# Hybrid decoder step on eight cores: squares of the norms added in pairs on VectorE before the ones-matmul, one unit later

## The chip, the cores and the metric

The kernel runs on all eight cores of one Trainium2 chip (trn2). The cores form two dies, 0 to 3 and 4 to 7. Every core runs the same program on its own tokens. The metric is the device time of the slowest core in microseconds.

## The reference

Two layers of a hybrid decoder trunk, for a prompt group (4 sequences of 4096 tokens) and a sample group (128 sequences of 8 tokens), with D = 1024. What matters here are the RMS norms, four per layer: before and after the mixing part, before and after the MLP.

```python
def rms_norm(x, g):
    y = x * rsqrt(mean(x * x, axis=-1) + 1e-6)
    return y * g

h = rms_norm(x, g_pre1) * (1 + sc1) + sh1
proj = h @ w_in                        # b, c, xc, q, k, v, gates
...                                    # short convolution and windowed attention
mixed = (g_conv * y_conv + g_attn * y_attn) @ w_o
x = x + ga1 * rms_norm(mixed, g_post1)
h2 = rms_norm(x, g_pre2) * (1 + sc2) + sh2
ff = square(relu(h2 @ w_ff1)) @ w_ff2
x = x + ga2 * rms_norm(ff, g_post2)
```

## The kernel before, in words

**Tiles.** A core has 2304 tokens in six tiles t = 0 to 5 of 384 tokens (the very first norm also takes 128 earlier ones). Features lie on the partitions, in eight chunks c of 128, and tokens on the free axis. The tiles go in pairs: the even one is A (S = 0, buffers xA, regA, bigA, sqA), the odd one B (xB, regB, bigB, sqB). The outer loops are the three pairs g and in them the two layers l, so there are twelve (tile, layer) bodies. Tile 0 of layer 1 has 256 columns; tile 5 also holds the 128 sample tokens, for which VectorE does additional small operations. In the profile all buffers of PSUM are called pall.

**Units.** A unit is one output chunk of a projection: eight matmuls of 128x128 weights by 384 columns into one PSUM bank, out of a ring of six (`dense`, L612). Weights (wslot, ten slots) are brought by DMAs that GpSimd issues in order. For a pair and layer the units run k, v, q, gates of A, the same of B, the second gates, cg, xc, bg with attention woven in, brc and bra of A and w_o of A, then the rest of brc, bra and w_o of B, ff1 of A, ff1 of B, the second halves, ff2 of both. An ff2 output takes 32 matmuls in four quarters, each of which counts as a unit.

**The order.** `order()` (L229) writes one list of steps, and each engine's program walks it and does its own part of every step, in that order. `weave` puts fills (lists of small steps) behind units, spread evenly by `spread`; `post_fills` and `pre_fills` (L147) make the fills of one norm, and `with_ssq` (L205) puts the statistics of w_o and ff2 outputs behind the units that follow them.

**One norm.** The steps and who does them:

- `sq`: ScalarE squares chunk c of x into one of three slots of sqA or sqB (`squares`, L932). For post norms the square is made from PSUM as the unit ends (`scaled`, L910), with a scaled copy next to it (L912).
- `sum` (only where `added` says so): VectorE adds squares (`sums`, L1238 on, recorded at L1026) into the float accumulator acc: chunks 0 and 1, then 2, then 3 into the square buffer.
- `ssq`: TensorE multiplies a square buffer by ones_m (1/1024 everywhere, 128x128), which sums over partitions, accumulating in bank 6 or 7 (`ssq`, L800). The profile shows it as pall<-sqA,ones_m or pall<-sqB,ones_m, at L586 like all matmuls.
- `rstd`: ScalarE makes the inverse root with Ln (L941) and Exp (L952).
- `res` (post norms), four of them, each two chunks wide: VectorE multiplies by rstd and adds to x, two operations of 768 columns.
- `xr` and `hh` (pre norms): VectorE multiplies x by rstd into tmp, ScalarE scales and shifts it to bf16 in regA or regB (L967), which the next projection reads.

Before, post2 of both tiles and post1 of A are `added` in fours (two ones-matmuls per norm). All pre1 and pre2 norms, and post1 of B, have eight ones-matmuls, one per chunk. The slots of the squares are freed by `sq_free` (L533): three squares later ScalarE waits until the earlier one has been read, by the ones-matmul or by the add.

In a fill list of a post norm followed by a pre norm (`post_fills` with lag 1), the residual steps and the pre norm overlap, one fill behind one unit:

```python
    for i in range(4):
        f[a + 1 + i] += [("res", post, t, l, 2 * i)]
    if nxt is not None:
        for i, p in enumerate(pre_fills(*nxt)):
            f[a + 1 + lag + i] += p
```

The square of chunks 2i and 2i+1 needs the x of residual step i. Lag is 4 where the next norm is pre1 of tile A of the next pair, whose x comes ahead by DMA into a buffer of its own; for B of the next pair x comes ahead too, and lag is 1.

Of the kernel before, what the change touches and what calls it, by code (L numbers as in the profile page):

```python
# [11 lines left out]
ALU = mybir.AluOpType  # L12
# [3 lines left out]
NCH = 8  # L16
# [115 lines left out]
    return [first + i * (n_units - first) // n_fills for i in range(n_fills)]  # L132


def added(which, t):

    return which == "post2" or (which == "post1" and t % 2 == 0)


def statistic(which, t, l, c):  # L140
    if not added(which, t):
        return [("ssq", which, t, l, c)]
    out = [("sum", which, t, l, c)] if c % 4 else []
    return out + ([("ssq", which, t, l, c)] if c % 4 == 3 else [])


def pre_fills(t, l, pre):  # L147
    f = [[] for _ in range(13)]
    for i in range(4):
        a, b = 2 * i, 2 * i + 1  # L150
        f[i] += [("sq", pre, t, l, a), ("sq", pre, t, l, b)]
        f[i + 1] += statistic(pre, t, l, a) + statistic(pre, t, l, b)
        f[6 + i] += [("xr", pre, t, l, a), ("xr", pre, t, l, b)]
        f[7 + i] += [("hh", pre, t, l, a), ("hh", pre, t, l, b)]
    f[5] += [("rstd", pre, t, l)]
    return f[:11]


def post_fills(t, l, post, lag, nxt):
    f = [[] for _ in range(18)]  # L160
    last = statistic(post, t, l, 7)
    a = len(last) - 1
    for x in last[:-1]:
        f[0] += [x]
    f[a] += last[-1:] + [("rstd", post, t, l)]
# [5 lines that stand above are left out]
    return [x for x in f if x]  # L171
# [33 lines left out]
def with_ssq(units, which):  # L205

    out, due, later = [], [], []
    for u in units:
        out.append(u)
        if u[0] not in DENSE:  # L210
            continue
        out += later + [x for x in due if x[0] == "sum"]
        later = [x for x in due if x[0] == "ssq"]
        due = []
        if (u[0] == "wo" or (u[0] == "ff2" and u[4] == 3)) and u[3] < 7:
            due = statistic(which, u[1], u[2], u[3])
    return out + later + due
# [11 lines left out]
def order():  # L229
# [13 lines left out]
    first1 = [[("ada", 1, s)] for s in (4, 5, 6, 7, 0, 1, 2, 3)]  # L243
    later1 = [[("ada", 1, s)] for s in (8, 9, 10, 11, 16, 17, 18, 19, 12, 13, 14, 15, 20, 21, 22, 23)]
    fills_b = pre_fills(1, 0, "pre1")
    for g in range(NG):
        for l in range(DEPTH):
# [159 lines left out]
def emit(nc, counts):  # L407
    plan = Plan(order())
    steps = plan.steps
# [41 lines left out]
    def sb(name, shape, dt):  # L451
        return es.enter_context(nc.sbuf_tensor(name, list(shape), dt))
# [3 lines left out]
    def signal(name, step=1):  # L456
        s = Signal(es.enter_context(nc.semaphore(name)), name, step, None if counts is None else counts[name])
        signals[name] = s
        return s
# [32 lines left out]
    ones_m = sb("ones_m", [128, 128], BF16)  # L492
# [16 lines left out]
    def bank(i):  # L509
        return pall[:, i * 512:(i + 1) * 512]  # L510
# [4 lines left out]
    ps_full = signal("ps_full")  # L515
    a_evac, a_sq, a_rstd, a_hb, a_exp, a_rd, a_set = (signal(n) for n in ("a_evac", "a_sq", "a_rstd", "a_hb", "a_exp", "a_rd", "a_set"))
    v_evac, v_u, v_norm, v_hb, v_prob, v_rd, v_mlp, v_set, v_kv, v_sum = (signal(n) for n in ("v_evac", "v_u", "v_norm", "v_hb", "v_prob", "v_rd", "v_mlp", "v_set", "v_kv", "v_sum"))
# [15 lines left out]
    def sq_free(act, key):  # L533

        n = plan.sq[key]
        if n < NSQ:
            return
        which, t, l, c = plan.sq_at[key[1] % 2, n - NSQ]
        if (which, t, l) == FIRST:
            return  # L540
        if not added(which, t) or c % 4 == 3:
            act.wait_ge(ps_full, "ssq", which, t, l, c)
        else:
            act.wait_ge(v_sum, which, t, l, max(c, c // 4 * 4 + 1))

    def sq_view(key, lo):
        g = Geo(key[1], key[2])
        if key[:3] == FIRST:
            return sq0[:, key[3], 128 + lo:512]
        return sqb[g.S][:, plan.sq[key] % NSQ, lo:TW]  # L550

    def acc_view(key, lo):
        if key[:3] == FIRST:
            return acc0[:, 128 + lo:512]
        return acc[:, key[1] % 2, lo:TW]
# [11 lines left out]
    def lo_of(which, t, l):  # L567
        g = Geo(t, l)
        return g.lo_k if which == "pre1" else g.lo
# [11 lines left out]
    def tensor_program(pe):  # L581
# [3 lines left out]
        def mm(out, lhsT, rhs, start, stop, **kw):  # L585
            return e.matmul(out, lhsT=lhsT, rhs=rhs, start=start, stop=stop, **kw)  # L586

        def claim(b):
            if b in emptied:
                pe.wait_ge(emptied[b][0], *emptied[b][1])  # L590
# [209 lines left out]
        def ssq(s):  # L800
            _, which, t, l, c = s
            g = Geo(t, l)
            lo = lo_of(which, t, l)
            if c == (3 if added(which, t) else 0):
                claim(6 + g.S)
            if added(which, t):
                pe.wait_ge(v_sum, which, t, l, c)
            else:
                pe.wait_ge(a_sq, which, t, l, c)
            ps_full.done(mm(bank(6 + g.S)[:, g.off + lo:g.W], ones_m[:], sq_view(s[1:], lo), c == (3 if added(which, t) else 0), c == NCH - 1), s)  # L810
            if c == NCH - 1:
                emptied[6 + g.S] = (a_rstd, (which, t, l))

# [201 lines left out]
            n_tmp += 1  # L1015
    xr_seq = [s_[1:] for s_ in steps if s_[0] == "xr"]
    xr_no = {k_: i_ for i_, k_ in enumerate(xr_seq)}
    last_sums = [[s_[1:] for s_ in steps if s_[0] == "sum" and s_[4] % 4 == 1 and s_[2] % 2 == i_] for i_ in range(2)]
    cg_seq = [s_[1:] for s_ in steps if s_[0] == "cg"]
    cg_no = {k_: i_ for i_, k_ in enumerate(cg_seq)}  # L1020

    def vector_program(dve):
        e = dve.e

        def tt(out, a, b, op):
            return e.tensor_tensor(out=out, in0=a, in1=b, op=op)  # L1026
# [211 lines left out]
        def sums(s):  # L1238
            _, which, t, l, c = s
            lo = lo_of(which, t, l)  # L1240
            key = s[1:4]
            av = acc_view(s[1:], lo)
            dve.wait_ge(a_sq, which, t, l, c)
            if c % 4 == 1:
                n = last_sums[key[1] % 2].index(s[1:])
                if n:
                    dve.wait_ge(v_sum, *last_sums[key[1] % 2][n - 1][:3], last_sums[key[1] % 2][n - 1][3] + 2)
                v_sum.done(tt(av, sq_view(key + (c - 1,), lo), sq_view(s[1:], lo), ALU.add), s[1:])
            else:
                dve.wait_ge(v_sum, which, t, l, c - 1)  # L1250
                out = sq_view(s[1:], lo) if c % 4 == 3 else av
                v_sum.done(tt(out, av, sq_view(s[1:], lo), ALU.add), s[1:])
# [330 lines left out]
```

## Time and profile before

| what | value |
|---|---|
| median of 3 runs | 2451.08 us (2450.49 to 2486.7) |
| the profiled execution, device time | 2449.02 us |
| its span, slowest core (core 4) | 2447.5 us |
| spans of all cores | 2444.8 to 2447.5 us |
| TensorE matmul busy | 2349.2 us, 96% |
| VectorE, ScalarE busy | 958.7 us, 1037.0 us |
| mean granted clock of TensorE | 0.996 to 0.997 |

The profiled execution's own time is the span and some 1.5 us around it. Busy time of a matmul is modelled: each lasts some 0.33 us while the next begins half that later, so idle time before one begins only when the last one has ended. In a timeline row the first number is the start from the span's start, the second how long the merged row lasts, xN how many instructions it holds, and in brackets stands the idle time of the engine before it with what ended it.

### The profile page before, as it was taken

How to read it: one execution, taken by the hardware profiler on the slowest of the kernel's cores; microseconds unless marked ns; L12 is line 12 of the kernel's file. 1: busy time of each engine (PE TensorE's matmuls, PEld its weight loads, DVE VectorE, ACT ScalarE, POOL GpSimd, SP SyncE). 2: the span in 40 equal slices, each digit the busy share in tenths (PEclk: the TensorE clock that was granted, in tenths of full speed). 3: DMA queues.
4: the chain of work that ended last, by engine and by line, in shares of the span. 5: the costliest groups of instructions: out<-in, count | busy, mean ns of one | idle time of the engine just before them, and what ended most of it. 6: DMA issues, size and time to landing. Idle time of an engine off the chain costs nothing.

```text
span 2447.5 us, 43394 instructions; the slowest of 8 cores (2444.8 to 2447.5 us)
## 1 busy us (share of the span) xinstructions
PE 2349.2 (96%) x15780; PEld 1397.9 (57%) x15780; DVE 958.7 (39%) x1838; ACT 1037.0 (42%) x1982; POOL 246.8 (10%) x471
## 2 busy tenths in 40 slices
PE   3999999999999999999999999999999999999997
PEld 1555566665667655556565555655565655555564
DVE  1165531326531416542234552142656114365413
ACT  3543542544252645263264354254425326444421
POOL 1111011011111010010110001101001101001000
PEclk9999999999999999999999999999999999999999
DMA  9988578589877984465665666578446756646642
GB/s 172 158 139 135 91 119 138 89 134 161 150 116 117 201 152 79 65 99 101 101 100 87 125 104 104 84 169 166 75 75 101 121 81 100 110 81 99 101 81 75
DMA packets 79755, 278.58 MB, mean 114 GB/s; under 512 B 9600, under 2 KB 11904, under 8 KB 79360
## 3 DMA queue, kind: packets, MB, share of 16 engines
q0 software_dynamic: 67248, 244.38, 61.8%
q1 hardware_dynamic: 12304, 31.43, 4.6%
q8 instruction: 134, 2.20, 0.4%
q14 instruction: 69, 0.57, 0.1%
HBM read 510.42 MB, written 13.65 MB: 214 GB/s over the span
## 4 chain that ended last, share of the span: by engine, by line
PE 86%; DVE 4%; issue 3%; ACT 3%; DMA 3%; SPq 0%; POOL 0%; DVEq 0%; ACTq 0%; POOLq 0%
PE pall L586 86%; DMA wslot<-w_ada 1%; DVE bigB L1026 1%; DVE bigA L1026 1%; DMA xB<-xin 1%; ACT regB L967 1%; DMA wslot<-w_o 1%; DVE xB L1026 0%; DVE tmp L1026 0%; DVE regB L1026 0%; ACT regA L967 0%; DMA xA<-xin 0%; DVE xA L1026 0%; ACT sqB L932 0%; ACT pall L941 0%
## 5 line engine op out<-in xcount | busy, mean ns | idle before, releaser
L586 PE MATMUL pall<-regB,wslot 128*128 128x384 bf16 x3888 | 667.0, 326 | 4.6 <-ACT regB L967 3.9
L586 PE MATMUL pall<-regA,wslot 128*128 128x384 bf16 (+4 forms) x3888 | 639.4, 318 | 5.9 <-ACT regA L967 4.4
L586 PEld LDWEIGHTS pall<-regB,wslot 128*128 128x128 bf16 x3888 | 375.4, 98 | 257.6 <-issue 17.5
L586 PEld LDWEIGHTS pall<-regA,wslot 128*128 128x128 bf16 x3888 | 373.1, 98 | 233.9 <-issue 24.9
L586 PE MATMUL pall<-bigB,wslot 128*128 128x384 bf16 (+1 forms) x2752 | 458.1, 323 | 3.0 <-DVE bigB L1026 3.0
L586 PE MATMUL pall<-bigA,wslot 128*128 128x384 bf16 (+1 forms) x2688 | 426.9, 317 | 4.0 <-DVE bigA L1026 3.4
L586 PEld LDWEIGHTS pall<-bigB,wslot 128*128 128x128 bf16 (+1 forms) x2752 | 262.7, 98 | 176.4 <-issue 6.8
L586 PEld LDWEIGHTS pall<-bigA,wslot 128*128 128x128 bf16 x2688 | 261.7, 98 | 155.6 <-issue 6.8
L910 ACT ACTIVATE sqA<-pall 128x384 bf16<-128x384 f32 (+1 forms) x96 | 45.3, 472 | 376.8 <-PE pall L586 372.6
L1345 POOL DMA_DIRECT2D wslot<-w_ff x192 | 101.3, 528 | 921.6 <-PE pall L586 921.6
L899 ACT ACTIVATE bigB<-pall 128x384 bf16<-128x384 f32 x192 | 94.1, 490 | 157.3 <-PE pall L586 157.3
L1345 POOL DMA_DIRECT2D wslot<-w_in x150 | 79.3, 530 | 609.4 <-PE pall L586 609.4
L899 ACT ACTIVATE bigA<-pall 128x384 bf16<-128x384 f32 (+1 forms) x192 | 90.4, 471 | 96.6 <-PE pall L586 96.1
L1026 DVE TENSOR_TENSOR PT<-expS,E 128x1024 bf16<-128x1024 f32 (+1 forms) x107 | 126.2, 1182 | 12.5 <-ACT expS L976 12.4
L1026 DVE TENSOR_TENSOR bigA<-bigA 128x768 bf16<-128x768 bf16 (+1 forms) x120 | 60.5, 533 | 148.5 <-ACT bigA L899 145.7
L910 ACT ACTIVATE sqB<-pall 128x384 bf16<-128x384 f32 x96 | 47.4, 494 | 158.5 <-PE pall L586 158.5
L846 ACT ACTIVATE tmp<-pall 128x384 f32<-128x384 f32 (+2 forms) x96 | 46.0, 480 | 155.1 <-PE pall L586 154.6
L976 ACT ACTIVATE expS<-pall 128x1024 f32<-128x1024 f32 x105 | 107.1, 1020 | 0.3 <-issue 0.2
L1026 DVE TENSOR_TENSOR bigB<-bigB 128x768 bf16<-128x768 bf16 x120 | 65.2, 556 | 96.5 <-ACT bigB L899 93.7
L1026 DVE TENSOR_TENSOR bigA<-pall,bigA 128x384 bf16<-128x384 f32 (+1 forms) x144 | 76.8, 534 | 66.0 <-PE pall L586 54.6
L1026 DVE TENSOR_TENSOR regA<-pall,tmp 128x384 bf16<-128x384 f32 (+2 forms) x48 | 25.7, 535 | 194.3 <-PE pall L586 194.3
L1026 DVE TENSOR_TENSOR bigB<-pall,bigB 128x384 bf16<-128x384 f32 x144 | 78.4, 554 | 39.9 <-PE pall L586 38.7
(132 smaller groups left out, 1745.3 us busy)
## 6 DMA issues: line engine op xcount, KB each, us to landing
wslot<-w_ff POOLq DMA_DIRECT2D x192, 512.0 KB, 7.8
wslot<-w_in POOLq DMA_DIRECT2D x150, 512.0 KB, 10.5
wslot<-w_ada POOLq DMA_DIRECT2D x48, 512.0 KB, 11.1
wslot<-w_brc POOLq DMA_DIRECT2D x24, 512.0 KB, 6.7
wslot<-w_bra POOLq DMA_DIRECT2D x24, 512.0 KB, 6.5
wslot<-w_o POOLq DMA_DIRECT2D x24, 512.0 KB, 8.3
xA<-xin SPq DMA_DIRECT2D x12, 384.0 KB, 8.0
xB<-xin SPq DMA_DIRECT2D x12, 384.0 KB, 15.7
```

The costliest lines, as they stand in the source:

```text
L586: return e.matmul(out, lhsT=lhsT, rhs=rhs, start=start, stop=stop, **kw)
L846: return e.activation(out=out, in_=in_, func=AF.Copy, **kw)
L899: a_evac.done(e.activation(out=big[g.S][:, s[3], g.lo:TW], in_=mid, func=AF.Relu), (s,))
L910: a_sq.done(e.activation(out=sq_view(key, g.lo), in_=bank(b)[:, g.off + g.lo:g.W], func=AF.Square), key)
L967: a_hb.done(e.activation(out=hb[g.S][:, c, g.off + lo:g.off + g.P], in_=tmp_view(s[1:], lo, g.P), func=AF.Identity, scale=der[:, l, ka, c, ...
L976: a_exp.done(e.activation(out=expS[:, n % 2, :], in_=pair(plan.bank[s]), func=AF.Exp), key)
L1026: return e.tensor_tensor(out=out, in0=a, in1=b, op=op)
L1345: w_here[k % NW].done(e.dma_start(out=wslot[:, k % NW, :], in_=w_d[name][l, s]), (k,))
```

## The change

The adds of fours stay where they were: post2 of both tiles and post1 of A. All other norms (pre1 and pre2 of every tile and layer, post1 of B) now add in pairs: VectorE adds the square of an even chunk to that of the odd one behind it, in place of the second, in bf16, and one ones-matmul takes the pair. So these have four adds and four ones-matmuls instead of eight ones-matmuls. In `pre_fills` the add stands in the fill behind that of its squares, where the ones-matmuls were, and the ones-matmul one fill later. The last add and the last ones-matmul of post1 of B are steps of their own in `post_fills` (from `statistic`), so its `rstd` comes one fill later too. A slot of a square is free again after the add (even chunk) or the ones-matmul (odd chunk).

```diff
-def added(which, t):
-
-    return which == "post2" or (which == "post1" and t % 2 == 0)
+def fold(which, t):
+
+    return 4 if which == "post2" or (which == "post1" and t % 2 == 0) else 2
 
 
 def statistic(which, t, l, c):
-    if not added(which, t):
-        return [("ssq", which, t, l, c)]
-    out = [("sum", which, t, l, c)] if c % 4 else []
-    return out + ([("ssq", which, t, l, c)] if c % 4 == 3 else [])
+    n = fold(which, t)
+    out = [("sum", which, t, l, c)] if c % n else []
+    return out + ([("ssq", which, t, l, c)] if c % n == n - 1 else [])
...
         f[i] += [("sq", pre, t, l, a), ("sq", pre, t, l, b)]
-        f[i + 1] += statistic(pre, t, l, a) + statistic(pre, t, l, b)
+        f[i + 1] += [("sum", pre, t, l, b)]
+        f[i + 2] += [("ssq", pre, t, l, b)]
...
-        if not added(which, t) or c % 4 == 3:
+        n = fold(which, t)
+        if c % n == n - 1:
             act.wait_ge(ps_full, "ssq", which, t, l, c)
         else:
-            act.wait_ge(v_sum, which, t, l, max(c, c // 4 * 4 + 1))
+            act.wait_ge(v_sum, which, t, l, max(c, c // n * n + 1))
...
-            if added(which, t):
-                pe.wait_ge(v_sum, which, t, l, c)
-            else:
-                pe.wait_ge(a_sq, which, t, l, c)
+            pe.wait_ge(v_sum, which, t, l, c)
...
-            if c % 4 == 1:
+            if fold(which, t) == 2:
+                sq = sq_view(s[1:], lo)
+                v_sum.done(tt(sq, sq_view(key + (c - 1,), lo), sq, ALU.add), s[1:])
+            elif c % 4 == 1:
```

What the edit moves is seen in two places of the engines' order.

VectorE, in ff1 of tile 0, layer 0, before: bigB,rstdB is the multiply and bigB,xB the add of a residual step of tile 1, tmp the first operation of the normed chunks that follow.

```order
L1026 TENSOR_TENSOR bigB<-bigB,rstdB 128x768
L1026 TENSOR_TENSOR xB<-bigB,xB 128x768
L1026 TENSOR_TENSOR bigB<-bigB,rstdB 128x768
L1026 TENSOR_TENSOR xB<-bigB,xB 128x768
L1026 TENSOR_TENSOR bigB<-bigB,rstdB 128x768
L1026 TENSOR_TENSOR xB<-bigB,xB 128x768
L1026 TENSOR_TENSOR bigB<-bigB,rstdB 128x768
L1026 TENSOR_TENSOR xB<-bigB,xB 128x768
L1026 TENSOR_TENSOR tmp<-xB,rstdB 128x384 x8
```

And after the change, at the same place (sqB<-sqB is the add of a pair of squares; in the changed file the line of these operations is 1025):

```order
L1025 TENSOR_TENSOR bigB<-bigB,rstdB 128x768
L1025 TENSOR_TENSOR xB<-bigB,xB 128x768
L1025 TENSOR_TENSOR bigB<-bigB,rstdB 128x768
L1025 TENSOR_TENSOR xB<-bigB,xB 128x768
L1025 TENSOR_TENSOR bigB<-bigB,rstdB 128x768
L1025 TENSOR_TENSOR xB<-bigB,xB 128x768
L1025 TENSOR_TENSOR sqB<-sqB 128x384
L1025 TENSOR_TENSOR bigB<-bigB,rstdB 128x768
L1025 TENSOR_TENSOR xB<-bigB,xB 128x768
L1025 TENSOR_TENSOR sqB<-sqB 128x384 x3
L1025 TENSOR_TENSOR tmp<-xB,rstdB 128x384 x8
```

The first add stands behind the third residual step and the others behind the fourth.

TensorE, at the same place, before: regA,wslot are the units of ff1 of tile 0, eight to a unit; the first row is the last statistic of post1 of tile 1, the pairs are those of its pre2.

```order
L586 MATMUL pall<-sqB,ones_m 128x384
L586 MATMUL pall<-regA,wslot 128x384 x24
L586 MATMUL pall<-sqB,ones_m 128x384 x2
L586 MATMUL pall<-regA,wslot 128x384 x8
L586 MATMUL pall<-sqB,ones_m 128x384 x2
L586 MATMUL pall<-regA,wslot 128x384 x16
L586 MATMUL pall<-sqB,ones_m 128x384 x2
L586 MATMUL pall<-regA,wslot 128x384 x8
L586 MATMUL pall<-sqB,ones_m 128x384 x2
L586 MATMUL pall<-regA,wslot 128x384 x64
```

And after the change, from the last statistic of post1 of tile 1 on (the line of all matmuls is 587 there):

```order
L587 MATMUL pall<-sqB,ones_m 128x384
L587 MATMUL pall<-regA,wslot 128x384 x32
L587 MATMUL pall<-sqB,ones_m 128x384
L587 MATMUL pall<-regA,wslot 128x384 x8
L587 MATMUL pall<-sqB,ones_m 128x384
L587 MATMUL pall<-regA,wslot 128x384 x16
L587 MATMUL pall<-sqB,ones_m 128x384
L587 MATMUL pall<-regA,wslot 128x384 x8
L587 MATMUL pall<-sqB,ones_m 128x384
L587 MATMUL pall<-regA,wslot 128x384 x48
```

Four units instead of three lie between the post norm's last ones-matmul and the pre norm's first, and that last one of post1 stands behind unit 1 now where it stood behind unit 0.

VectorE, in bra of tile 1 beside post1 and pre2 of tile 0, after the change (bigB<-pall,bigB is the gating of a unit's output, bigB<-bigB the merge of two outputs; before, the same rows without those of sqA<-sqA):

```order
L1025 TENSOR_TENSOR bigA<-bigA,rstdA 128x768
L1025 TENSOR_TENSOR xA<-bigA,xA 128x768
L1025 TENSOR_TENSOR sqA<-sqA 128x384
L1025 TENSOR_TENSOR bigB<-pall,bigB 128x384 x2
L1025 TENSOR_TENSOR bigB<-bigB 128x768
L1025 TENSOR_TENSOR bigA<-bigA,rstdA 128x768
L1025 TENSOR_TENSOR xA<-bigA,xA 128x768
L1025 TENSOR_TENSOR sqA<-sqA 128x384
L1025 TENSOR_TENSOR bigB<-pall,bigB 128x384
L1025 TENSOR_TENSOR sqA<-sqA 128x384
L1025 TENSOR_TENSOR bigB<-pall,bigB 128x384
L1025 TENSOR_TENSOR bigB<-bigB 128x768
```

The first two rows are the third residual step; each add is a row that gating and merging now stand behind.

## Rows read from the trace of the kernel before

**Rows 1.** The page: DMA by slices, and the chain that ended last.

```profile
DMA  9988578589877984465665666578446756646642
...
PE 86%; DVE 4%; issue 3%; ACT 3%; DMA 3%; SPq 0%; POOL 0%; DVEq 0%; ACTq 0%; POOLq 0%
```

**Rows 2.** Groups by line: name, shapes, count | busy us, mean ns | idle us before, releasers.

```profile
L586 PE MATMUL pall<-sqB,ones_m 128*128 128x384 bf16 x156 | 46.8, 327 | 19.1 <-ACT sqB L932 13.9 <-DVE sqB L1026 2.0 <-ACT sqB L910 0.7
...
L586 PE MATMUL pall<-sqA,ones_m 128*128 128x384 bf16 (+1 forms) x112 | 32.1, 319 | 8.7 <-ACT sqA L932 6.6 <-DVE sqA L1026 0.2
...
L1026 DVE TENSOR_TENSOR bigA<-bigA 128x768 bf16<-128x768 bf16 x100 | 52.6, 555 | 125.3 <-ACT bigA L899 122.8 <-DVE bigA L1026 0.5
...
L1026 DVE TENSOR_TENSOR acc<-sqA 128x384 f32<-128x384 bf16 x20 | 11.2, 559 | 121.3 <-ACT sqA L910 121.3
...
L1026 DVE TENSOR_TENSOR bigA<-bigA 128x512 bf16<-128x512 bf16 x20 | 7.9, 422 | 23.3 <-ACT bigA L899 22.8
```

**Rows 3.** Timeline of TensorE, ff1 of tile 0, layer 0.

```profile
295.08 0.32 PE L586 MATMUL pall<-sqB,ones_m 128*128 128x384 bf16 x1
295.24 4.06 PE L586 MATMUL pall<-regA,wslot 128*128 128x384 bf16 x24
299.76 0.73 PE L586 MATMUL pall<-sqB,ones_m 128*128 128x384 bf16 x2 [0.46 <-ACT sqB L932]
...
306.82 10.56 PE L586 MATMUL pall<-regA,wslot 128*128 128x384 bf16 x64
```

**Rows 4.** Timeline of VectorE, same place.

```profile
296.98 0.96 DVE L1026 TENSOR_TENSOR bigB<-bigB,rstdB 128x768 f32<-128x768 f32 x1 [4.40 <-ACT rstdB L952]
...
302.78 0.95 DVE L1026 TENSOR_TENSOR bigB<-bigB,rstdB 128x768 f32<-128x768 f32 x1
```

**Rows 5.** Timeline, bra and w_o of tile 1, layer 0.

```profile
269.69 0.49 PE L586 MATMUL pall<-sqA,ones_m 128*128 128x384 bf16 x2
...
274.38 1.01 DVE L1026 TENSOR_TENSOR bigB<-pall,bigB 128x384 bf16<-128x384 f32 x2
...
277.90 1.02 DVE L1026 TENSOR_TENSOR bigB<-pall,bigB 128x384 bf16<-128x384 f32 x2
...
279.32 2.44 PE L586 MATMUL pall<-bigB,wslot 128*128 128x384 bf16 x14
...
281.55 0.56 DVE L1026 TENSOR_TENSOR bigB<-bigB 128x768 bf16<-128x768 bf16 x1
...
282.26 0.97 PE L586 MATMUL pall<-bigB,wslot 128*128 128x384 bf16 x5 [0.50 <-DVE bigB L1026]
```

**Rows 6.** Timeline, ff2 of tile 1, layer 0.

```profile
448.81 4.06 PE L586 MATMUL pall<-bigB,wslot 128*128 128x384 bf16 x24
...
450.38 0.96 DVE L1026 TENSOR_TENSOR regA<-regA,rstdA 128x768 f32<-128x768 f32 x1 [2.80 <-ACT rstdA L952]
...
460.52 2.76 PE L586 MATMUL pall<-bigB,wslot 128*128 128x384 bf16 x16
```

**Rows 7.** Timeline, q and gates of tile 2, layer 1.

```profile
1232.67 5.36 PE L586 MATMUL pall<-regA,wslot 128*128 128x384 bf16 x32
...
1235.54 0.96 DVE L1026 TENSOR_TENSOR regB<-regB,rstdB 128x768 f32<-128x768 f32 x1 [3.76 <-ACT rstdB L952]
...
1245.42 4.87 PE L586 MATMUL pall<-regA,wslot 128*128 128x384 bf16 x29
```

**Rows 8.** Timeline of TensorE: q5 of tile 0, layer 0; later a stop.

```profile
67.73 7.47 PE L586 MATMUL pall<-regA,wslot 128*128 128x384 bf16 x45
...
478.08 0.73 PE L586 MATMUL pall<-sqB,ones_m 128*128 128x384 bf16 x2 [1.99 <-ACT sqB L932]
```

**Rows 9.** Windows, core 4: us, busy by engine, PEclk, DMA share, GB/s.

```profile
479.90:483.20 3.30, 3.19 (x14) 2.12 (x15) 3.00 (x4) 1.97 (x5) 0.00 (x0) 0.50 0.00 0
```

**Rows 10.** Windows, core 1, same columns.

```profile
51.20:54.60 3.40, 3.19 (x11) 1.50 (x12) 0.00 (x0) 2.04 (x5) 0.00 (x0) 0.52 0.98 207
```

**Rows 11.** Windows, core 5, same columns.

```profile
64.80:67.80 3.00, 3.00 (x11) 1.42 (x10) 0.00 (x0) 0.44 (x1) 0.00 (x0) 0.51 0.98 229
```

More of the change, by code:

```diff
@@ L803, in ssq @@
             lo = lo_of(which, t, l)
-            if c == (3 if added(which, t) else 0):
+            first = c == fold(which, t) - 1
+            if first:
                 claim(6 + g.S)
-            if added(which, t):
-                pe.wait_ge(v_sum, which, t, l, c)
-            else:
-                pe.wait_ge(a_sq, which, t, l, c)
-            ps_full.done(mm(bank(6 + g.S)[:, g.off + lo:g.W], ones_m[:], sq_view(s[1:], lo), c == (3 if added(which, t) else 0), c == NCH - 1), s)
+            pe.wait_ge(v_sum, which, t, l, c)
+            ps_full.done(mm(bank(6 + g.S)[:, g.off + lo:g.W], ones_m[:], sq_view(s[1:], lo), first, c == NCH - 1), s)
             if c == NCH - 1:
@@ L1017, in emit @@
     xr_no = {k_: i_ for i_, k_ in enumerate(xr_seq)}
-    last_sums = [[s_[1:] for s_ in steps if s_[0] == "sum" and s_[4] % 4 == 1 and s_[2] % 2 == i_] for i_ in range(2)]
+    last_sums = [[s_[1:] for s_ in steps if s_[0] == "sum" and fold(s_[1], s_[2]) == 4 and s_[4] % 4 == 1 and s_[2] % 2 == i_] for i_ in range(2)]
     cg_seq = [s_[1:] for s_ in steps if s_[0] == "cg"]
```

## The prediction

> **What bounds the kernel now.** I read the page first. Matmuls are 86% of the chain that ended last [rows 1]: whatever is taken out of TensorE's stream counts, if the stream does not wait instead. So I next asked who feeds it at the places the change touches. The ones-matmuls (line 586, out of sqA and sqB) number 156 + 112 after the eight of the start, and TensorE sat idle 19.1 + 8.7 us before them, mostly for ScalarE's squares [rows 2]. Then the timelines of single places, since a norm is a chain: statistic, Ln and Exp, four residual steps on VectorE, squares, ones-matmuls, next norm. Two facts carry the rest. A matmul of 384 columns passes every 0.162 us: 64 in 10.56 us, the last one's own 0.33 taken off [rows 3]. Eight are a unit, 1.30 us. A residual step (multiply and add, 768 wide) takes VectorE 1.93 us: from 296.98 to 302.78 it does three [rows 4]. During a residual run VectorE is slower than TensorE's units, and it takes its work in program order.
>
> **The change, part by part.** *Removed:* 12 pre1 and 12 pre2 norms and six post1 norms of the second tile go from eight ones-matmuls to four, 120 in all. Four stand at the start, where TensorE waits for DMA anyway. At 0.162 us, 116 are worth 18.8 us at most.
>
> *Added:* 120 adds of bf16, 384 wide. Before has none of that form. All-bf16 operations take 422 ns at 512 wide and 555 at 768 [rows 2], a slope of 0.52 ns per element, so 384 wide should take 0.355 us. The bounds are 0.28 (behind another operation, as starts overlap) and 0.56, the mixed add of 384 [rows 2]. I take 0.355. The sum is 43 us of VectorE time, nearly all where it has room. Their cost is their place.
>
> *Moved:* in `pre_fills` the squares of chunks 2i and 2i+1 stay at fill i, the add goes to i+1 and the matmul to i+2. In the same fills stand the residual steps, one per fill, each ahead of the norm's work. The first add is therefore queued behind the third residual step, and the second behind the fourth, as the order of VectorE shows. Before, the first ones-matmul needed one residual step and a square (2.78 us from 296.98 to 299.76 [rows 3, 4]). Now it needs three steps and an add. With R the start of the first residual step, it can go at R + 5.80 + 0.355 + 0.15 = R + 6.31 (0.15 is what lies between an operation's end and a waiting matmul, as from the merge at 281.55, 0.56 long, to 282.26 [rows 5]). The second pair's: its step runs from R + 6.08 and takes 1.94, so R + 8.53. It is one unit later on TensorE, but three residual steps are worth 4.5 units.
>
> *In ff1 of the first tile* (6 places), counted from 295.08. Before, R is 1.90 later [rows 3, 4], and unit 11 ends at 306.82 + 4 x 1.30, 16.94 after 295.08 [rows 3]. Now the last statistic of post1 stands one unit later: R = 1.30 + 1.90 = 3.20. TensorE finishes units 2 to 5 at 6.66 and waits to 9.51, 2.85 us; 0.34 for the matmul after a stop, unit 6, at 11.15; waits to 11.73; then five more units and two ones-matmuls, 18.89. Loss 1.95 each. With 256 columns it is 1.7, with the last tile's sample work on VectorE some 2.2: 11.9 us.
>
> *In brc and bra of the second tile* (6). VectorE also drains these units. The third residual step ends where the 274.38 row starts [rows 5], so the add ends at 274.74 and the matmul goes at 274.89, where TensorE is ready from 269.69 + 2.60 = 272.3. Bra 4 ends at 276.53. The fourth step ends at 278.18 (0.28 later than the row at 277.90), the second add at 278.54, the matmul goes at 278.69. Bra 5, 6, 7 and one ones-matmul end at 283.09. Before, bra 7 ended at 280.62 (eight matmuls from 279.32) and w_o could pass its sixth matmul at 282.26, 1.64 later, after gate and merge [rows 5]. The same 1.64 gives 284.73, loss 2.47. The five others come out at 2.1 to 2.5: 14.5 us. In w_o behind it ScalarE (squares, copies, normed chunks) is the limit, so the four matmuls saved there bring nothing; two adds in VectorE's way may cost 0.1 each, 0.6 us.
>
> *In ff2* (3, layer 0). TensorE reaches the first matmul 4 units after 448.81, at 454.01; R is 450.38 [rows 6], so it waits to 456.69, then to 458.91, and starts the unit after the last ones-matmul at 463.47 where it was 460.52 + 1.30 = 461.82. Loss 1.65, 1.64 and 1.07: 4.4 us. Two more places of this kind (layer 1) have residual and norm four fills apart: no stall, four matmuls and two short waits less, 1.0 saved each.
>
> *In k, v, q* (3 + 2). Units q0 to q4 end at 1232.67 + 6.50 = 1239.17; R is 1235.54 [rows 7], the matmul goes at 1241.85 and gate 0 starts near 1247.14 instead of 1245.42. Losses 1.7, 1.6, and 0.5 where before had already stopped and lost its clock. Two places with x loaded ahead did not wait for residuals at all and now do, through VectorE's queue: 2.4 and 2.3. Together 8.5 us.
>
> *Start.* The second tile's first norm waits for x by DMA. With the statistic one unit later q5 could start 2.1 us before its 67.73 [rows 8], by the stops that go. But the DMA engines are full for the first two slices of the page [rows 1], and the weights for the next units share them, so I take 1.5 gained.
>
> Sum of waits: 11.9 + 14.5 + 0.6 + 4.4 + 8.5 - 2.0 - 1.5 = 36.4 us lost.
>
> *Clock.* All matmuls above are at 2.4 GHz. Before has a few stops as long as the new ones. Behind the one that ends at 478.08 (1.99 us idle [rows 8], little work after it) core 4 shows a granted clock of 0.50, the 1.2 GHz level, for the 3.3 us from 479.9 [rows 9], and each other core has a stretch below 1 there too. Of the stops of the start, one (near 54) cost core 1 its clock (0.52 [rows 10]) and one (near 67) cost three cores of eight (core 5: 0.51 [rows 11]). That is 12 of 24. A low stretch under a full stream costs half its length, 1.65 us. The new stops, 2.4 to 2.9 us and twice over 4, number 20. In bra the low stretch mostly falls into the second stop and costs 0.3; in the 14 others I take two in three, as the new stops are longer than the 1.99: 14 x 0.67 x 1.65 + 6 x 0.3 = 17.3 us. Bounds: 0 and 20 x 1.65 = 33.
> The Trainium skill speaks against the change here: TensorE: Matmul & The Clock Gate, section HAM oscillation — how this bites in real kernels, says that a wait which recurs in every round of a loop can bring the clock down in each round and is paid again each time. By that rule all twenty places would pay, and the sum would be the upper bound; the start's rows, where half the stops cost nothing, speak for less.
>
> Total 53.7 us. The profiled execution took 2449.0 us (span 2447.5). It gives 2503; the median of the runs shown lies 2.1 higher, so 2505 us. About 2% is what a measurement of this kernel can tell from no change; that line is at 2500.
>
> **Rivals.**
> *The clock holds.* Stalls as worked out, no low stretches: 2451 + 36 = 2487 us. For it: near 54 seven cores of eight kept their clock.
> *Every new stop costs the clock*, as in the sentence on the skill, but from rows: 36 + 33 over 2451, 2520 us. For it: at 480 all eight cores fell.
> *Half absorbed.* The waits hide behind what TensorE would wait for later anyway (normed chunks, merges), or VectorE's queue is shorter than I read: 18 us, 2469. Against it: after the residuals the critical chain goes through TensorE alone.
> *The gain that is asked for.* Were the first add free to go when its squares are there, as it would be with residual steps under a unit long, the unit of delay would cover it: 18.8 us of matmuls and some 20 of the 27.8 us idle before ones-matmuls go, 2451 - 39 = 2412. It decides at one residual step under 1.30 us; rows 4 say 1.93. So this ends faster, but against the rows.
>
> **How the numbers follow.** Forecast 0.45, clock holds 0.25, every stop 0.15, half absorbed 0.10, gain 0.05. The first reaches from 2492 to 2514 for adds of 0.28 to 0.56 us (two adds lie in each of 20 chains, so some 6 us up) and for one low stretch in two or in all but a few. Four fifths of it are over 2500. Slower by over 2%: 0.36 + 0.15 and a little of the clock-holds case, 0.53. Within 2%: 0.45. Faster: 0.02, the gain only if it is larger than worked out. Range 2476 to 2520: it leaves out the gain, most of half absorbed and half of every stop.
>
> **What would show it.** In ff1 of (tile 0, layer 0) TensorE idle 2.5 to 2.9 us before a ones-matmul, released by VectorE's add of sqB, and a second, shorter one after the next unit; VectorE's add right behind the third residual step; in bra two stops of 2 to 2.5 us; idle before ones-matmuls near 80 us in all instead of 27.8; the new add at 0.36 us; granted clocks of 0.5 for about 3.3 us at some ten places of each core. Wrong would be: ones-matmuls without idle before them, adds ahead of the residual steps, or time lost elsewhere (weights by DMA, banks).

## The result, and the profile of the changed kernel

The changed kernel takes 2506.33 us (median of 4 runs, 2505.21 to 2507.22) against 2450.82 us beside it: ratio 1.0226, 95% interval 1.0214 to 1.0238, so 55 us more. In this study some executions were disturbed by a slower state of the chip; every ratio below leaves them out, and where a ratio is turned into us it is taken times 2451 us.

The page of the changed kernel, slowest core (core 7): TensorE's busy time and the chain that ended last.

```profile
PE 2349.3 (94%) x15660; PEld 1396.4 (56%) x15660; DVE 996.6 (40%) x1958; ACT 1042.0 (42%) x1982; POOL 246.8 (10%) x471
...
PE 83%; DVE 6%; issue 5%; ACT 3%; DMA 3%; DVEq 0%; POOL 0%; SPq 0%; ACTq 0%; POOLq 0%
```

Matmuls fell from 86% of the chain [rows 1] to 83%, and VectorE rose from 4% to 6%. The groups by line say where it came in: count | busy us, mean ns | idle us before, releasers.

```profile
L587 PE MATMUL pall<-sqB,ones_m 128*128 128x384 bf16 x84 | 28.5, 341 | 49.0 <-DVE sqB L1025 48.9
...
L587 PE MATMUL pall<-sqA,ones_m 128*128 128x384 bf16 x60 | 20.4, 340 | 30.3 <-DVE sqA L1025 30.2
...
L587 PE MATMUL pall<-sqA,ones_m 128*128 128x256 bf16 x8 | 2.2, 271 | 2.6 <-DVE sqA L1025 2.6
...
L1025 DVE TENSOR_TENSOR sqB<-sqB 128x384 bf16<-128x384 bf16 x72 | 25.5, 355 | 63.5 <-ACT sqB L931 48.8 <-ACT sqB L909 14.5 <-issue 0.2
```

There are 152 matmuls with ones where there were 268 [rows 2], 18.8 us less at 0.162 us each. But TensorE stands 49.0 + 30.3 + 2.6 = 81.9 us ahead of them where it stood 27.8, and nearly all of it ends with VectorE's add, which before did not exist. The add itself takes 355 ns.

The stop in ff1 of the first tile, layer 0, on TensorE and then on VectorE:

```profile
302.77 2.44 PE L587 MATMUL pall<-regA,wslot 128*128 128x384 bf16 x14
308.29 0.32 PE L587 MATMUL pall<-sqB,ones_m 128*128 128x384 bf16 x1 [3.08 <-DVE sqB L1025]
308.52 1.46 PE L587 MATMUL pall<-regA,wslot 128*128 128x384 bf16 x8
310.49 0.32 PE L587 MATMUL pall<-sqB,ones_m 128*128 128x384 bf16 x1 [0.51 <-DVE sqB L1025]
```

```profile
303.93 0.95 DVE L1025 TENSOR_TENSOR bigB<-bigB,rstdB 128x768 f32<-128x768 f32 x1
304.98 0.96 DVE L1025 TENSOR_TENSOR xB<-bigB,xB 128x768 f32<-128x768 f32 x1
305.86 0.95 DVE L1025 TENSOR_TENSOR bigB<-bigB,rstdB 128x768 f32<-128x768 f32 x1
306.91 0.96 DVE L1025 TENSOR_TENSOR xB<-bigB,xB 128x768 f32<-128x768 f32 x1
307.79 0.35 DVE L1025 TENSOR_TENSOR sqB<-sqB 128x384 bf16<-128x384 bf16 x1
308.06 0.95 DVE L1025 TENSOR_TENSOR bigB<-bigB,rstdB 128x768 f32<-128x768 f32 x1
```

These rows and the next ones are core 7's. The add starts as the third residual step ends, is done at 308.14, and the matmul goes 0.15 us later. The stop here was 0.46 us before [rows 3] and is 3.08 us now. In brc and bra of the second tile the same happens twice in a row:

```profile
274.44 0.32 PE L587 MATMUL pall<-sqA,ones_m 128*128 128x384 bf16 x1 [2.43 <-DVE sqA L1025]
274.60 1.46 PE L587 MATMUL pall<-bigB,wslot 128*128 128x384 bf16 x8
278.23 0.32 PE L587 MATMUL pall<-sqA,ones_m 128*128 128x384 bf16 x1 [2.17 <-DVE sqA L1025]
278.40 4.44 PE L587 MATMUL pall<-bigB,wslot 128*128 128x384 bf16 x16
```

The last row shows the second loss: 16 matmuls take 4.44 us where at full clock they take 2.76 [rows 6]. The windows behind the two stops (us, busy by engine, granted clock, DMA share, GB/s):

```profile
277.60:279.20 1.60, 0.97 (x6) 0.65 (x7) 1.31 (x4) 1.01 (x2) 0.00 (x0) 1.00 1.07 202
279.20:283.20 4.00, 4.00 (x17) 1.94 (x15) 1.37 (x3) 0.55 (x2) 0.53 (x1) 0.57 0.34 38
283.20:284.80 1.60, 1.60 (x12) 0.95 (x11) 0.96 (x3) 0.24 (x1) 0.00 (x0) 1.00 0.93 179
```

The granted clock is 1.00 before, 0.57 over 4 us (the 1.2 GHz level for most of them), and 1.00 again. Read through the whole span in windows of 0.8 us, core 4 has 17 places with such a clock, 75 us in all, where before had the one near 480 [rows 9] (the kernel's last 11 to 14 us, low in both, left aside).

### The profile page after: what moved, and what is told of

It is laid out like the page before. It is cut to its first block, busy times and chain, and to the rows that moved or that the text cites. A ratio compares the mean times of both kernels' runs of the same rounds, so it can differ in the third digit from the quotient of the medians.

```text
span 2504.9 us, 43326 instructions; the slowest of 8 cores (2497.1 to 2504.9 us)
## 1 busy us (share of the span) xinstructions
PE 2349.3 (94%) x15660; PEld 1396.4 (56%) x15660; DVE 996.6 (40%) x1958; ACT 1042.0 (42%) x1982; POOL 246.8 (10%) x471
## 4 chain that ended last, share of the span: by engine, by line
PE 83%; DVE 6%; issue 5%; ACT 3%; DMA 3%; DVEq 0%; POOL 0%; SPq 0%; ACTq 0%; POOLq 0%
PE pall L587 83%; DVE bigB L1025 2%; DMA wslot<-w_in 2%; DVE bigA L1025 1%; DMA wslot<-w_ada 1%; DVE regB L1025 1%; ACT regB L966 1%; DVE regA L1025 1%; ACT regA L966 1%; DVE tmp L1025 0%; DVE sqB L1025 0%; ACT bigB L911 0%; ACT pall L940 0%; DMA xA<-xin 0%; DVE xB L1025 0%
## 5 line engine op out<-in xcount | busy, mean ns | idle before, releaser
L587 PE MATMUL pall<-regA,wslot 128*128 128x384 bf16 (+4 forms) x3888 | 652.8, 323 | 9.2 <-DMA wslot<-w_in 5.4
L587 PEld LDWEIGHTS pall<-regA,wslot 128*128 128x128 bf16 x3888 | 378.6, 99 | 244.9 <-issue 39.0
L587 PE MATMUL pall<-bigB,wslot 128*128 128x384 bf16 (+1 forms) x2752 | 467.7, 328 | 2.1 <-DVE bigB L1025 2.1
## 6 DMA issues: line engine op xcount, KB each, us to landing
xB<-xin SPq DMA_DIRECT2D x12, 384.0 KB, 15.5
```

## The experiments

T1 is the theory of the prediction: the adds stand behind residual steps in VectorE's queue, TensorE stops, and its clock falls behind the stops. Against it stood VectorE's load as such, the unit of delay, and the clock as the main part. Every ratio is to the kernel before on the same chip; runs 1 to 4 shared one chip, 5 to 8 a second, 9 and 10 a third. Where a shift between two kernels is given, it is the start of the same matmul in both traces, compared.

**1. The add at the head of its unit.** In `post_fills`, of the changed kernel:

```diff
-            f[a + 1 + lag + i] += p
+            f[a + 1 + lag + i] = [x for x in p if x[0] == "sum"] + f[a + 1 + lag + i] + [x for x in p if x[0] != "sum"]
```

> The changed kernel, but with each pair's add put at the head of its unit, ahead of the residual step that it stood behind on VectorE. Nothing else differs: as many adds, as many matmuls with ones, in the same units on TensorE. Theory T1 (the loss is made by where the add stands in VectorE's queue, and by the clock that falls after these stops): the first matmul with ones no longer waits for the third residual step, the stops of 2 to 3 us ahead of the matmuls with ones shrink to under 1 us, their idle time falls from 82 us to 15 to 30 us, few stretches at half clock are left, and the time is about 2450 us (2440 to 2460), like before. Rival T2 (VectorE's added work, or the sum that comes a unit later, makes the loss): the time stays at 2500 to 2510 us. Rival T3 (the clock falls whatever the stops are): about 2470.

Measured: 2461.63 us, ratio 1.0037 (1.0022 to 1.0051), 9 us over before. As many adds, as many matmuls with ones, in the same units of TensorE, and 46 of the 55 us are gone. So the place of the adds, with the same load and the same delay, makes these 46. The groups by line of this run:

```profile
L587 PE MATMUL pall<-sqB,ones_m 128*128 128x384 bf16 x84 | 27.5, 327 | 33.8 <-DVE sqB L1025 33.7
...
L587 PE MATMUL pall<-sqA,ones_m 128*128 128x384 bf16 x60 | 19.5, 325 | 18.6 <-DVE sqA L1025 18.5
```

The time lies just above the range expected, and the idle time did not fall to 15 to 30 us, but with the 1.4 us of the narrow ones to 53.8. The first stops did go (in bra of core 4 from 2.42 to 0.50, in ff1 from 3.07 to 1.15), while the second one in bra stayed at 2.1 to 2.2 in five of six places: there the second add still stands behind a residual step, two evictions and a merge of bra. Core 4:

```profile
277.45 0.48 PE L587 MATMUL pall<-sqA,ones_m 128*128 128x384 bf16 x1 [2.18 <-DVE sqA L1025]
```

Seven low stretches are left on core 4, four of them behind that second stop. Two more follow stops of 2.71 and 2.40 us in k, v, q (at 482 and 689), so there too a stop is left. Of what core 4 still loses against before, 12 us, all but the small change lies in brc, bra and w_o of the second tile.

**2 and 3. The pre-norms alone, the second tile's post-norm alone.** Run 2 is the changed kernel and run 3 the kernel before, with this `fold` (and the matmul waiting for ScalarE's square where the fold is 1):

```diff
 def fold(which, t):
-    return 4 if which == "post2" or (which == "post1" and t % 2 == 0) else 2
+    if which == "post1" and t % 2:            # run 2
+        return 1
+    return 4 if which in ("post1", "post2") else 2
...
+    if which in ("pre1", "pre2"):             # run 3
+        return 1
+    return 4 if which == "post2" or t % 2 == 0 else 2
```

> The changed kernel with the second tile's post-norm of w_o back to eight matmuls with ones, so only the pre-norms are paired. T1: nearly the whole loss stays, 2500 to 2508 us, since the stops stand ahead of the pre-norms' matmuls. A rival in which the later statistic of the second tile's w_o makes a sizeable part of the loss expects 2485 to 2495.

Measured: 2503.69 us, ratio 1.0207 (1.0191 to 1.0223). With the pre-norms alone paired, 51 of the 55 us are there.

> The kernel before with only the second tile's post-norm of w_o paired; the pre-norms have eight matmuls with ones each, one unit after their squares. T1: no stop is added, 2449 to 2454 us. The rival of the later statistic expects 2460 or more.

Measured: 2457.6 and 2460.0 us, where before took 2451.3 to 2453.4 on the same chip. There is no interval for it, but neither is in the range expected (2449 to 2454), and the second reaches the rival's: pairing the post-norm saves 24 matmuls (3.9 us) and ends some 6 us later. Its trace shows it in w_o of the last tile, core 4, TensorE and then VectorE:

```profile
2259.71 0.32 PE L588 MATMUL pall<-sqB,ones_m 128*128 128x384 bf16 x1 [0.46 <-DVE sqB L1029]
...
2263.57 0.32 PE L588 MATMUL pall<-sqB,ones_m 128*128 128x384 bf16 x1 [0.94 <-DVE sqB L1029]
...
2267.10 0.32 PE L588 MATMUL pall<-sqB,ones_m 128*128 128x384 bf16 x1 [0.56 <-DVE sqB L1029]
```

```profile
2261.14 1.02 DVE L1029 TENSOR_TENSOR tmp<-xA,rstdA 128x384 f32<-128x384 f32 x2
2262.86 0.29 DVE L1029 TENSOR_TENSOR bigB<-pall,der 128x128 f32<-128x128 f32 x1 [0.70 <-ACT bigB L915]
2263.07 0.35 DVE L1029 TENSOR_TENSOR sqB<-sqB 128x384 bf16<-128x384 bf16 x1
```

The add stands behind the last tile's sample work, which waits for ScalarE's copy. The same queue, another neighbour. The two places of the last tile cost about 3 us each on cores 1 and 4 (a low stretch behind the second one on core 4 left aside). Some 2 us of each come in w_o; the last 0.6 and 1.0 come only where ff1 of the last tile waits for its normed chunks, as the norm ends later. That part is what the rival of the later statistic said, at these two places. The other four places are within 1 us of before.

**4. The delay, with a fourth square buffer.** The kernel before, no add, the second tiles' pre-norms a unit later, and a fourth buffer for that tile's squares:

```diff
-NSQ = 3
+NSQ = (3, 4)
...
-        f[i + 1] += statistic(pre, t, l, a) + statistic(pre, t, l, b)
+        f[i + 1 + t % 2] += statistic(pre, t, l, a) + statistic(pre, t, l, b)
```

(`NSQ` is indexed by the tile's parity where it is used.)

> The kernel before with no add at all, but the second tiles' eight pre-norm matmuls with ones a unit later (with a fourth square buffer for that tile, so that ScalarE's squares do not wait for them). T1: the unit's delay by itself does no harm and takes away most of the 19 us that TensorE stands ahead of matmuls with ones that read the second tile's squares, so 2430 to 2445 us. The rival in which the later unit makes a part of the loss (a later inverse root of the mean square) expects 2455 to 2480.

Measured: 2442.49 us, ratio 0.9956 (0.9940 to 0.9972). This is faster than both kernels: the unit of delay and the fourth buffer together are worth 11 us. What either gives alone was not tried. The group of the second tile, 19.1 us before [rows 2]:

```profile
L586 PE MATMUL pall<-sqB,ones_m 128*128 128x384 bf16 x156 | 43.9, 326 | 11.3 <-ACT sqB L932 7.2 <-DVE sqB L1026 2.0 <-ACT sqB L910 0.7
```

So the delay of these norms is no part of the loss, and no cost of the later inverse root shows here.

**5. TensorE kept busy in its stops.** The changed kernel, with idle matmuls ahead of the wait in `ssq` (how many at each place is in the expectation):

```diff
+            free = 0 if g.S == 0 else 384
+            for _ in range(warm_up(which, t, l, c)):
+                mm(bank(6 + g.S)[:, free:free + 128], ones_m[:], ones_m[:], first, first)
             pe.wait_ge(v_sum, which, t, l, c)
```

> The changed kernel with idle matmuls (ones by ones, 128 columns wide, into unused columns of the statistics' bank, read by nobody) filling the stops: 40 ahead of the first matmul with ones of each pre-norm (70 at the two places with stops of 4.3 to 4.6 us, 16 at the one of 1.0 us, none where there was no stop or a transfer made it), and 32 ahead of the second one in the first tile's pre-norm in bra. They take nothing off the waits, only TensorE is not idle in them. The clock theory: the stops' ends stay where they were, the 17 to 20 stretches of 3.4 us at half clock on each core vanish but for two or three, and the time falls by 12 to 25 us to 2482 to 2494 us. If the low clock costs nothing by itself (its stretches lie where TensorE would wait anyway), the time stays at 2500 to 2510 us.

Measured: 2487.81 and 2489.75 us, ratio 1.0151 (1.0127 to 1.0176). The place in bra on core 4, in the changed kernel:

```profile
272.17 0.32 PE L587 MATMUL pall<-sqA,ones_m 128*128 128x384 bf16 x1 [2.42 <-DVE sqA L1025]
272.33 2.58 PE L587 MATMUL pall<-bigB,wslot 128*128 128x384 bf16 x8
275.96 0.48 PE L587 MATMUL pall<-sqA,ones_m 128*128 128x384 bf16 x1 [1.05 <-DVE sqA L1025]
276.23 4.30 PE L587 MATMUL pall<-bigB,wslot 128*128 128x384 bf16 x16
280.37 0.33 PE L587 MATMUL pall<-sqA,ones_m 128*128 128x384 bf16 x1
```

and here, the same core and view:

```profile
275.48 0.32 PE L595 MATMUL pall<-sqA,ones_m 128*128 128x384 bf16 x1 [0.21 <-DVE sqA L1036]
275.64 1.46 PE L595 MATMUL pall<-bigB,wslot 128*128 128x384 bf16 x8
276.94 1.95 PE L595 MATMUL pall<-ones_m 128*128 128x128 bf16 x32
279.28 0.32 PE L595 MATMUL pall<-sqA,ones_m 128*128 128x384 bf16 x1 [0.39 <-DVE sqA L1036]
279.44 2.76 PE L595 MATMUL pall<-bigB,wslot 128*128 128x384 bf16 x16
282.04 0.33 PE L595 MATMUL pall<-sqA,ones_m 128*128 128x384 bf16 x1
```

From the first to the second matmul with ones it is 3.79 us in the one and 3.80 in the other: VectorE sets that, and a clock at half changes nothing. From the second to the third it is 4.41 against 2.76. So a low stretch is free as far as the next stop covers it, and costs 1.65 us where the stream is full. Past the start, core 4 has no low stretch left before the kernel's end. On core 4 the idle matmuls end before the add does at nearly every place, so they take little or nothing off TensorE themselves. In ratios the clock is 1.0226 - 1.0151 = 0.0075, 18 us of the 55. With both intervals it is 12 to 25. The other 37 us are waits.

**6. Every add twice.**

```diff
-                v_sum.done(tt(sq, sq_view(key + (c - 1,), lo), sq, ALU.add), s[1:])
+                v_sum.done(tt(sq, sq_view(key + (c - 1,), lo), sq, ALU.add), ("one",) + s[1:])
+                dve.wait_ge(v_sum, "one", *s[1:])
+                v_sum.done(tt(sq, sq, sq, ALU.max), s[1:])
```

> The changed kernel with every pair's add followed by a second operation of the same shape (the larger of the sum with itself, in place), for which the matmul with ones waits. VectorE has 0.35 to 0.45 us more at each of 72 pairs, 25 to 32 us in all. T1 (only what stands ahead of a stop's end counts): the end of each of the 20 or so long stops comes 0.35 to 0.45 us later, and the second one in bra again, so +8 to +14 us: 2514 to 2521 us. If VectorE's load were what makes the loss: +25 us or more. If the adds were hidden: 2506 us.

Measured: 2535.46 us, ratio 1.0339 (1.0319 to 1.0360), 28 us over the changed kernel. The expectation's count was wrong: there are 120 pairs, not 72, and at 0.46 us for the second operation (a merged row of two lasts 0.81 us, one 0.35) VectorE has 55 us more. With the count put right, T1 gives about 12 us (the 20 long stops and the six second ones in bra, at 0.46 us), and the load paid in full gives 55. The 28 us lie between, and by the bound that the expectation set for load (25 us or more) T1 missed. The long stops did grow by some 0.5 us, in bra of core 4 from 2.42 to 2.90:

```profile
275.28 0.32 PE L587 MATMUL pall<-sqA,ones_m 128*128 128x384 bf16 x1 [2.90 <-DVE sqA L1025]
275.44 1.46 PE L587 MATMUL pall<-bigB,wslot 128*128 128x384 bf16 x8
279.54 0.32 PE L587 MATMUL pall<-sqA,ones_m 128*128 128x384 bf16 x1 [2.64 <-DVE sqA L1025]
```

The second stop there grew from 1.05 to 2.64, but that is mostly TensorE's own pace: the eight matmuls between take 1.46 us here and 2.58 at the low clock of the changed kernel, and from stop to stop it is 4.26 us against 3.79. Against the changed kernel, brc, bra and w_o of the second tile lose 9 to 11 us more (cores 4 and 7), ff1 6 to 10, ff2 and k, v, q 5 to 9. So the sentence that only the long stops count is wrong: operations put into VectorE's queue behind them are paid too, in part. How much of that is load and how much place, this run does not tell.

**7. No add in the pre-norms.** This kernel leaves out half of the squares of every pre-norm but the first, so its outputs are wrong and only its time is of use.

```diff
-        f[i + 1] += [("sum", pre, t, l, b)]
...
-            pe.wait_ge(v_sum, which, t, l, c)
+            if which in ("pre1", "pre2") and (which, t, l) != FIRST:
+                pe.wait_ge(a_sq, which, t, l, c)
+            else:
+                pe.wait_ge(v_sum, which, t, l, c)
```

> The changed kernel without the adds of the pre-norms: the matmul with ones takes the second square of each pair alone, a unit later, so the statistic lacks half of its squares; the second tile's post-norm keeps its pairs. This has the 72 or so fewer matmuls with ones (about 12 us) and the unit of delay, and no wait for VectorE. T1: no stops of 2 to 3 us, nearly full clock, and a time under before's by the 12 us and by most of the 18 us that before stands ahead of these matmuls: 2420 to 2435 us. If the unit's delay makes a part of the loss, the time stays above 2453 us.

Measured: 2432.48 us, ratio 0.9918 (0.9894 to 0.9942). That is 20 us under before, in the range. The 116 fewer matmuls with ones (not 72) are worth 18.8 us, and TensorE's idle time ahead of the rest is 21.3 + 6.2 = 27.5 us, as much as before:

```profile
L588 PE MATMUL pall<-sqB,ones_m 128*128 128x384 bf16 x84 | 27.3, 326 | 21.3 <-ACT sqB L935 12.3 <-DVE sqB L1029 8.8
...
L588 PE MATMUL pall<-sqA,ones_m 128*128 128x384 bf16 x60 | 19.5, 325 | 6.2 <-ACT sqA L935 5.9 <-DVE sqA L1029 0.2
```

Of it 8.8 us now end with an add of the post-norm, which is still paired (2.0 before). So this is what the edit had to give, if the adds of the pre-norms cost nothing. It is more than run 4 gives, and in every run with these adds they took more than it.

**8. Without the unit of delay.**

```diff
-        f[i + 2] += [("ssq", pre, t, l, b)]
+        f[i + 1] += [("ssq", pre, t, l, b)]
```

> The changed kernel with each pair's matmul with ones in the same unit as its add, a unit earlier than in the change. T1: the sums are ready at the same moments, TensorE has one unit less (1.3 us, 8 matmuls of 384 columns) to do ahead of each first one, so the 20 or so long stops grow by about 1.3 us each and the time rises by 15 to 30 us to 2520 to 2536 us. A theory in which the unit's delay is a cost expects less than 2506 us.

Measured: 2604.50 us, ratio 1.0623 (1.0604 to 1.0641): 98 us over the changed kernel, not 15 to 30. The sign is T1's, the size is not. On core 4 the six places in ff1 cost 1 to 2.5 us each, those in ff2 and k, v, q 1 to 3, as expected. The six in bra cost 9 to 11. VectorE there, and TensorE beside it:

```profile
274.61 0.35 DVE L1025 TENSOR_TENSOR sqA<-sqA 128x384 bf16<-128x384 bf16 x1
278.26 0.56 DVE L1025 TENSOR_TENSOR bigB<-pall,bigB 128x384 bf16<-128x384 f32 x1 [3.29 <-PE pall L587]
280.82 0.56 DVE L1025 TENSOR_TENSOR bigB<-pall,bigB 128x384 bf16<-128x384 f32 x1 [2.00 <-PE pall L587]
...
283.89 0.35 DVE L1025 TENSOR_TENSOR sqA<-sqA 128x384 bf16<-128x384 bf16 x1
```

```profile
275.11 0.48 PE L587 MATMUL pall<-sqA,ones_m 128*128 128x384 bf16 x1 [5.04 <-DVE sqA L1025]
...
284.38 0.48 PE L587 MATMUL pall<-sqA,ones_m 128*128 128x384 bf16 x1 [3.67 <-DVE sqA L1025]
```

The next pair's add is queued behind evictions of bra's next units, which TensorE computes only after the matmul with ones (the rows wait 3.29 and 2.00 us for TensorE). So each engine stands while the other works, and the two run in turn: 9.3 us from stop to stop. Here the unit of delay is what lets them overlap.

**9. The pairs added on GpSimd.** The adds go into GpSimd's queue, between its issues of weights (the line of the add alone is shown):

```diff
-                v_sum.done(tt(sq, sq_view(key + (c - 1,), lo), sq, ALU.add), s[1:])
+                p_sum.done(e.tensor_tensor(out=sq, in0=sq_view((which, t, l, c - 1), lo), in1=sq, op=ALU.add), st[1:])
```

> The changed kernel with the adds of two squares on GpSimd, which otherwise only issues the weights' transfers, instead of VectorE (its queue has the transfers and the adds in the order of the program; the first tile's post-norm and all of post2 keep their sums on VectorE). The add then waits for its squares alone and not for residual steps. T1: if an add of 128x384 takes GpSimd under some 1.5 us, the stops of 2 to 5 us and the low clock go, and the time is like that of the run without adds: 2425 to 2445 us, under before's. If GpSimd's add takes 3 us or more, or slows VectorE's operations beside it, or holds back the transfers behind it: 2460 us or more.

Measured: 2476.53 and 2479.74 us, ratio 1.0114 (1.0084 to 1.0143). It is 27 us better than the changed kernel and 28 worse than before, so the hope of 2425 to 2445 fell, though the add is short of the 1.5 us set as its condition. The groups by line (GpSimd's add, then two of VectorE):

```profile
L1360 POOL TENSOR_TENSOR sqB<-sqB 128x384 bf16<-128x384 bf16 x72 | 79.7, 1108 | 141.3 <-ACT sqB L932 128.8 <-ACT sqB L910 12.3
```

```profile
L1026 DVE TENSOR_TENSOR bigB<-bigB,rstdB 128x768 f32<-128x768 f32 x24 | 27.8, 1160 | 26.6 <-ACT rstdB L952 26.6
...
L1026 DVE TENSOR_TENSOR xB<-bigB,xB 128x768 f32<-128x768 f32 x24 | 26.6, 1110 | 2.5
```

The add takes 1.1 us instead of 0.36 (the profile's times of GpSimd are rough), and the two groups of VectorE shown went from 953 and 958 ns to 1160 and 1110. TensorE still stood 64 us ahead of matmuls with ones that read square buffers, 61 of them until GpSimd's add. How much of it is the add's length and how much VectorE's slowing was not separated. The Trainium skill, SBUF — State Buffer, section 🔬 SBUF: two separate sides, says that GpSimd and a VectorE operation with two SBUF inputs hold a shared pair of ports in turn. The longer VectorE rows agree with it.

**10. The change without its place in bra.** The changed kernel, pre2 of the first tile as before:

```diff
 def fold(which, t):
+    if which == "pre2" and t % 2 == 0:
+        return 1
...
```

> The changed kernel with one place undone: the first tile's pre2, whose statistic is taken in the second tile's brc and bra, has its eight matmuls with ones a unit after their squares again. The forecast charged this place 14.5 us of stops and 1.8 us of clock, so by its numbers the time falls by 16 us to 2490 us. By the shift of the work between the two traces (3.6 to 4.3 us at each of the six places, the last 6) it falls by 24 us or so, to 2478 to 2485 us, with the clock's two low stretches in a row gone from each of them.

Measured: 2487.79 us, ratio 1.0149 (1.0119 to 1.0178). That is 0.0077 less, 19 us; with both intervals 11 to 27. By the time alone it lies between the forecast's 16 and the 24 read from the shifts, and tells neither out. The traces tell more. Over brc, bra and w_o of the second tiles the changed kernel falls 23.8 us behind before on core 4 and 24.7 on core 7, this one still 3.1 on both. So the place costs 21 to 22 us, and the 24 had the paired post-norm of w_o in it. The low stretches in a row are gone, as expected: core 4 has 11 single ones where the changed kernel had 17 places, five of them double.

## Why the prediction was right, and where its terms were not

The forecast was 2505 us and the result is 2506.3. Its two terms fit as sums: 36.4 us of waits against 37 measured, 17.3 us of clock against 18 (12 to 25, run 5). By place, the shift of run 5 against before shows the waits, and that of the changed kernel against run 5 the clock (cores 4 and 7):

| place | waits charged | waits measured | clock charged | clock measured |
|---|---|---|---|---|
| bra and w_o (6) | 15.1 | 17.0, 17.0 | 1.8 | 6.8, 7.7 |
| ff1 (6) | 11.9 | 11.1, 10.8 | 6.6 | 6.5, 2.6 |
| ff2 (3) | 4.4 | 4.3, 4.3 | 3.3 | 1.7, 2.2 |
| k, v, q (5) | 8.5 | 8.2, 8.6 | 5.5 | 4.4, 8.2 |

So the waits are right place by place, but for the last tile's w_o. The clock is right in its sum alone (by these shifts 19 and 21 us). What the table leaves out is the start, and elsewhere a saving of 2.7 and 2.9 us where 2.0 were charged. Step by step:

- *The add's duration*, 0.355 us from a slope between two widths [rows 2]: measured 355 ns.
- *Where the add stands*: right behind the third residual step, and the matmul with ones 0.15 us behind it. The stops forecast for ff1 were 2.85 and about 0.6, and are 3.08 and 0.51. The two of bra were forecast as ready at 272.3 and gone at 274.89, then 276.53 and 278.69: 2.6 and 2.2 us against 2.43 and 2.17, and 3.80 us from one to the other against 3.79. Run 1 shows that the place in the queue makes 46 of the 55 us.
- *Idle before matmuls with ones*, near 80 us: 81.9.
- *The clock's division missed.* The prediction had the low stretch "mostly" fall into bra's second stop, at 0.3 us each, 1.8 us in all. It does when it begins behind the first stop. But the second stop brings down the clock too, and behind it the stream is full. From first to third matmul with ones core 4 lost 1.6, 0, 1.8, 1.7, 0 and 1.9 us against run 5, 7 us for the term of 1.8. The other 14 places gave 12.6 and 13.0 us on the two cores, less than the 15.5 charged. The two errors cancel in part, and that the sum came within 1 us is luck.
- *Post1 of the second tile was mis-sized.* 0.6 us for w_o was to be all. The four places ahead of the last tile lose 2.1 to 2.3 us each in run 5, where 2.1 to 2.5 were charged, and the two of the last tile 4.1 to 4.2. Run 3 ends some 6 us later than before, and leaving this part out of the change gives 0.0019 of the ratio, 5 us, with intervals that overlap. It is the last tile's sample work ahead of the adds, on the same queue as everything else, and the later end of that norm (run 3).
- *The start* was charged with a gain of 1.5 us. It moved by -2.6 us on core 4 and +1.1 on core 7, so it is spread, not a gain.
- *The rule of the Trainium skill* (TensorE: Matmul & The Clock Gate, section HAM oscillation — how this bites in real kernels), that a recurring wait can be paid in clock each time, was taken as a rival at 2520 us. The prediction held the rows of the start against it, "where half the stops cost nothing". That was misread: half is right with the stop near 480 counted in, of the start's own stops 12 of 16 kept their clock. Of 20 stops over 2.4 us on core 4 (one of them in the start), 17 were followed by a low stretch, more than the two in three charged. The trace agrees with the rule as far as the clock falls nearly each time. It does not as far as it is paid each time: 75 us at half clock would cost 37 under a full stream, and cost 18, as part of it lay in other stops (run 5 shows that for bra).
- *The gain that is asked for* was put at 2412 us with free adds. Run 7 has 2432: the matmuls' 18.8 us come, the 20 us of old stops do not. Run 4 gets 11 us without a pair, with its fourth buffer.
- *Bra as a whole* costs 21 to 22 us (run 10), where the forecast had 14.5 + 1.8. Most of what it lacked is clock.

Open: what part of run 6 is load, the two causes in run 9, and how run 4's gain divides between the delay and the buffer.

## What to carry to other kernels

Before work is moved from the bounding engine to an idle one, look at what stands ahead of it in that engine's queue at that place, not at its share of busy time: 0.36 us behind three steps of 1.93 us held up TensorE for 3 us. Put an operation that another engine waits for ahead of the ones that nobody waits for yet, and give a value that crosses engines a unit of slack before anything else: that, with a fourth buffer, beat both kernels here (run 4), and without the slack the changed kernel lost 98 us more (run 8). Price a stop with the clock behind it: a third of this loss was that, and in bra it was paid only where no other stop followed.

## What the runs showed of the hardware beyond that

After 17 of 20 stops of 2.4 to 4.6 us on core 4 of the changed kernel the granted clock fell to the 1.2 GHz level; after three of 2.5 us it did not. Idle matmuls of 128 columns in the stops kept it at full (run 5). GpSimd adds 384 columns of bf16 in 1.1 us where VectorE takes 0.36, and VectorE's two-input operations of 768 in f32, in groups of 20 and 24, took 1.04 to 1.17 us in the mean instead of 0.95 to 0.96 (run 9).
